# Merge weights of an attention layer made for pairs of tiles instead of single tiles

**Profiler page.** The page is one execution under the profiler, slowest core; times in us unless marked ns, Lnnn a source line. Parts: engine busy times, 40 slices in busy tenths (PEclk is TensorE's granted clock), DMA queues, the critical chain, the costliest instruction groups (busy, mean ns, idle before and its releaser), DMA issues.

```text
span 2227.8 us, 43164 instructions
## 1 busy us (share of the span) xinstructions
PE 2171.4 (97%) x16008; PEld 2022.9 (91%) x16019; DVE 1536.4 (69%) x2375; ACT 988.5 (44%) x1868; POOL 480.2 (22%) x674
## 2 busy tenths in 40 slices
PE   7999999999999999999999999999999999999998
PEld 7999999999999977777777887598999999999998
DVE  4778888887656677365463777676888888875554
ACT  4655555555434533122121444455555555554342
POOL 1002223222200145053251220010122233221000
PEclk8999999999999999999999999999999999999999
DMA  6225777788985522222232797631467777889764
GB/s 188 86 83 162 200 207 189 190 216 214 295 258 180 171 94 81 100 81 95 95 104 103 244 285 195 188 124 48 129 171 206 208 192 200 205 228 318 213 193 140
DMA packets 243995, 383.28 MB, mean 172 GB/s; under 512 B 21736, under 2 KB 117784, under 8 KB 241971
## 3 DMA queue, kind: packets, MB, share of 16 engines
q1 hardware_dynamic: 207778, 284.24, 39.5%
q0 software_dynamic: 31328, 92.66, 19.1%
q10 hardware_dynamic: 4760, 4.68, 0.6%
HBM read 303.65 MB, written 173.98 MB: 214 GB/s over the span
## 4 chain that ended last, share of the span: by engine, by line
PE 91%; DVE 4%; DMA 3%; ACT 2%; issue 1%; SPq 0%; ACTq 0%; POOL 0%; DVEq 0%; POOLq 0%
PE ps L1233 38%; PE ps L1323 20%; PE ps L2065 6%; PE ps L2067 6%; PE ps L2066 6%; PE ps L2297 2%; PE ps L2710 2%; PE ps L2270 1%; DMA kvt<-kvs 1%; PE ps L2281 1%; PE ps L418 1%; PE ps L2237 1%; PE ps L853 1%; PE ps L2059 1%; PE ps L2060 1%; PE ps L479 1%
## 5 line engine op out<-in xcount | busy, mean ns | idle before, releaser
L1233 PE MATMUL ps<-hT,w 128*128 128x258 f32 x2752 | 462.1, 285 | 4.2 <-DVE w L1075 2.3
L1233 PEld LDWEIGHTS ps<-hT,w 128*128 128x128 f32 x2752 | 388.1, 191 | 5.1 <-DVE w L1075 2.7
L1233 PE MATMUL ps<-lT,w 128*128 128x258 f32 x1376 | 278.2, 284 | 0.0
L1233 PE MATMUL ps<-hB,w 128*128 128x258 f32 x1344 | 231.7, 284 | 3.7 <-DVE ub L1434 3.7
L2065 PE MATMUL ps<-wq,xh 128*128 128x512 f32 x576 | 227.7, 395 | 0.9 <-DVE wq L1892 0.9
L2067 PE MATMUL ps<-wq,xl 128*128 128x512 f32 x576 | 227.4, 395 | 0.0
L2066 PE MATMUL ps<-wq,xh 128*128 128x512 f32 x576 | 226.9, 394 | 0.0
L1233 PEld LDWEIGHTS ps<-lT,w 128*128 128x128 f32 x1376 | 215.2, 191 | 0.0
L1323 PE MATMUL ps<-gdh,wda 128*128 128x258 f32 x1184 | 198.9, 284 | 0.0
L1233 PEld LDWEIGHTS ps<-hB,w 128*128 128x128 f32 x1344 | 193.1, 192 | 4.1 <-DVE ub L1434 4.1
L1323 PE MATMUL ps<-gdh,wdb 128*128 128x258 f32 x1152 | 193.4, 284 | 0.0
(11 more groups left out here) (338 smaller groups left out, 4839.2 us busy)
## 6 DMA issues: line engine op xcount, KB each, us to landing
stage<-in_w_up SPq DMA_DIRECT2D x176, 256.0 KB, 3.8
wsum<-in_w_down POOLq DMA_DIRECT2D x132, 256.0 KB, 5.4
gs<-cb SPq DMA_DIRECT2D x44, 516.0 KB, 6.7
stage<-wsum SPq DMA_DIRECT2D x88, 256.0 KB, 3.0
tsum<-gs POOLq DMA_DIRECT2D x66, 258.0 KB, 7.4
tsum<-gneg POOLq DMA_DIRECT2D x66, 258.0 KB, 7.9
stage<-in_w_down SPq DMA_DIRECT2D x58, 256.0 KB, 3.1
stage<-in_w_kv SPq DMA_DIRECT2D x24, 512.0 KB, 3.9
```

Of the source, the lines that this page charges most:

```text
L1233: mm = pe.matmul(ps[:, bank + c, 0:HB], w, m[:, c * HB:(c + 1) * HB], start=(first and i == 0), stop=(i == len(parts) - 1), skip_group_che ...
```

**Timings so far.**

| | before |
|---|---|
| median of 3 runs | 2228.45 us |
| lowest and highest run | 2225.63 and 2229.6 us |
| the profiled execution | 2229.66 us, span 2227.8 us |
| TensorE (PE) busy | 2171.4 us, 97% |
| VectorE (DVE) busy | 1536.4 us, 69% |
| ScalarE (ACT) busy | 988.5 us, 44% |
| GpSimd (POOL) busy | 480.2 us, 22% |
| mean granted TensorE clock | 0.986 of full speed |
| matmuls of the output projection (L2710) | first at 1462.2 us, last at 1514.2 us |

**Computes.**

```python
for g, (win, dil) in enumerate(ATTN_GROUPS):      # three groups
    ...
    outs.append(o)                                # B, T, 8 heads, 64
    lses.append(lse)                              # B, T, 8 heads
wts = jax.nn.softmax(jnp.stack(lses, axis=0), axis=0)
o = jnp.sum(wts[..., None] * jnp.stack(outs, axis=0), axis=0)
return jnp.einsum('bte,ed->btd', o.reshape(B, T, HEADS_PER_GROUP * HEAD_DIM).astype(q.dtype), w_o)
```

**Patch.** The buffer `ow` of the small weight tensors grows from two tiles to four. `first`, `exps` and the weight part of `second` (now `weights_of`) act on two tiles at once. The places of these steps, and of ScalarE's `middle` and `hi`, in the engines' lists change too. The semaphore `mg_v` now counts ten for a pair instead of seven for a tile.

```diff
-        ow = sb("ow", [P, 2, 4, GROUPS * HEADS], F32, r1)
+        ow = sb("ow", [P, 4, 4, GROUPS * HEADS], F32, r1)
...
-        MG = 7
+        MG = 10
...
+            def first(u):
+                nm = of_pair(u, slice(QW, QW + HEADS))
+                for t in (2 * u, 2 * u + 1):
+                    v.wait_ge(mg_in[t % 4], 16 * (t // 4 + 1))
+                if u >= 2:
+                    v.wait_ge(mg_p, 2 * u - 2)
+                    v.wait_ge(mg_v, MG * (u - 1))
+                nc.vector.tensor_reduce(pair(u, 0)[:, :, 0:8], nm.rearrange("p t g h -> p t h g"), AX.X, ALU.min).then_inc(mg_a, 1)
+                v.wait_ge(mg_a, 2 * u + 1)
+                nc.vector.tensor_tensor(by_group(pair(u, 1)), every_group(pair(u, 0)[:, :, 0:8]), nm, ALU.subtract).then_inc(mg_a, 1)
+
+            def weights_of(u):
+                n = MG * u
+                den = of_pair(u, slice(QW + HEADS, OW))
+                e, ed, w = (pair(u, i) for i in (1, 2, 3))
+                v.wait_ge(mg_e, u + 1)
+                nc.vector.tensor_tensor(by_group(ed), by_group(e), den, ALU.mult).then_inc(mg_v, 1)
+                v.wait_ge(mg_v, n + 1)
+                nc.vector.tensor_reduce(pair(u, 0)[:, :, 8:16], ed.rearrange("p t (g h) -> p t h g", g=GROUPS), AX.X,
+                                        ALU.add).then_inc(mg_v, 1)
+                v.wait_ge(mg_v, n + 2)
+                nc.vector.reciprocal(pair(u, 0)[:, :, 16:24], pair(u, 0)[:, :, 8:16]).then_inc(mg_v, 1)
+                v.wait_ge(mg_v, n + 3)
+                nc.vector.tensor_tensor(by_group(w), by_group(e), every_group(pair(u, 0)[:, :, 16:24]), ALU.mult).then_inc(mg_v, 1)
...
             first(0)
             for t in range(8):
-                if t < 7:
-                    first(t + 1)
+                if t % 2 == 0:
+                    weights_of(t // 2)
                 second(t)
+                if t % 2 and t < 7:
+                    first(t // 2 + 1)
                 if t == 0:
                     dve_diagonal(v, 1)
                 if t >= 2:
...
+            exps(0)
             for t in range(8):
-                exps(t)
-                if t:
-                    middle(t - 1)
-                if t >= 2:
-                    hi(t - 2)
+                middle(t)
+                if t >= 1:
+                    hi(t - 1)
+                if t % 2 and t < 7:
+                    exps(t // 2 + 1)
                 if t == 3:
                     samples()
                 if t == 3:
                     act.wait_ge(sm_st, 14)
                     split_wo(3)
-            middle(7)
-            hi(6)
             hi(7)
...
             def turn(t):
-                pe.wait_ge(mg_v, MG * (t + 1))
+                pe.wait_ge(mg_v, MG * (t // 2) + 7 + 3 * (t % 2))
                 pe.wait_ge(mg_p, t + 1)
```

More of the change, by code:

```diff
@@ L2521, in dve_merge, with pair @@
         def dve_merge(v):
[L2522 to L2525, removed]
-                if t >= 2:
[L2527 to L2533, removed]
+            def pair(u, i):
+                return ow[:, 2 * (u % 2):2 * (u % 2) + 2, i, :]
@@ new lines, in of_pair, with by_group, every_group @@
+            def of_pair(u, cols):
+                return om[:, 2 * (u % 2):2 * (u % 2) + 2, :, cols]
+            def by_group(t):
+                return t.rearrange("p t (g h) -> p t g h", g=GROUPS)
+            def every_group(t):
+                return t.unsqueeze(2).to_broadcast([P, 2, GROUPS, HEADS])
+            def first(u):
[8 more added lines that the diff above has]
+                nc.vector.tensor_tensor(by_group(pair(u, 1)), every_group(pair(u, 0)[:, :, 0:8]), nm, ALU.subtract).then_inc(mg_a, 1)
@@ L2539, in second @@
             def second(t):
[L2540 to L2556, removed]
+                b, n = t % 2, MG * (t // 2) + 4 + 3 * (t % 2)
+                w = ow[:, t % 4, 3, :]
+                v.wait_ge(mg_v, MG * (t // 2) + 4)
                 if t >= 2:
@@ L2560, in second @@
                 nc.vector.tensor_tensor(**weighted(ot[:, b, 1, :], om[:, t % 4, 2, 0:QW], w[:, 16:24])).then_inc(mg_v, 1)
-                v.wait_ge(mg_v, n + 6)
+                v.wait_ge(mg_v, n + 2)
                 nc.vector.tensor_tensor(ot[:, b, 0, :], ot[:, b, 0, :], ot[:, b, 1, :], ALU.add).then_inc(mg_v, 1)
@@ L2630, in act_merge, with exps @@
         def act_merge(act):
[L2631 to L2634, removed]
+            def exps(u):
+                act.wait_ge(mg_a, 2 * u + 2)
+                e = ow[:, 2 * (u % 2):2 * (u % 2) + 2, 1, :]
+                nc.scalar.activation(e, e, ACT.Exp).then_inc(mg_e, 1)
             def hi(t):
@@ L2640, in middle @@
             def middle(t):
-                act.wait_ge(mg_v, MG * t + 4)
+                act.wait_ge(mg_v, MG * (t // 2) + 4)
                 for h in range(HEADS):
                     row = om[:, t % 4, 1, h * HD:(h + 1) * HD]
-                    ins = nc.scalar.activation(row, row, ACT.Copy, scale=ow[:, t % 2, 3, 8 + h:9 + h])
+                    ins = nc.scalar.activation(row, row, ACT.Copy, scale=ow[:, t % 4, 3, 8 + h:9 + h])
                 ins.then_inc(mg_p, 1)
```

**Estimate beforehand.** The prediction took TensorE, 97% busy, to bound the kernel. Turn 5, net of the opening's gain, the later turn 4 and the vanished load wait, came 1.7 us late, with nothing won back: 2230.3 us, range 2227.3 to 2234.0.

**After the run.** New time over old: 1.0022, so close to no change.

The changed kernel takes 2233.41 us (median of 20 runs, 2229.42 to 2239.35). The kernel before, run beside it, takes 2229.02 us (20 runs, 2224.83 to 2236.48). The ratio is 1.0022, with a 95% interval of 1.0013 to 1.0030: the change costs 2.9 to 6.7 us. The profiled execution of the changed kernel took 2232.8 us, with a span of 2230.9 us and a mean granted clock of 0.984.

A forecast was written before the change was run, and what follows sets the result against it.

The forecast's parts named there:

- ScalarE's new order: Middle of the merge: ScalarE evicts turn 2 before samples and split, VectorE waits for both, turn 4 starts 2.8 us later.
- the opening: Start of the merge: first turn (TensorE's transposition of a tile) some 0.4 us later; second, samples and turn 2 0.7 earlier.
- the wait for the load of tile 6: Ahead of turn 5: TensorE's wait of 1.05 us goes, so net turn 5 comes 1.7 us late.
- nothing later would win the time back: After turn 5: VectorE stays ahead of TensorE, so the 1.7 us stay lost.
- a second stretch of half clock: Behind a new gap of about 3.5 us ahead of turn 4: possible half clock over projection work, about 3 us more.
- The other side: Turns 2 and 3 run at full clock because the opening is tighter; gives back some 3 us, ending at 2227 us.

**Why the prediction was right in its direction and low in its size.**

The main cause: ScalarE works its list in order, and the change put the high-part eviction of turn 2, which must wait for TensorE, ahead of the sample eviction and the split of the last quarter of `w_o`. VectorE needs those before it makes the weights of tiles 4 and 5. TensorE stood 4.31 us ahead of the transposition of tile 4, where it had stood 0.34. With the sample eviction and the split put behind the eviction of turn 2 in the kernel before, and nothing else changed, the wait was 4.37 us and the ratio to before 1.0018 (1.0008 to 1.0028), against 1.0022 (1.0013 to 1.0030) for the change. With the pairs kept and the order taken back, the wait was 0.85 us and the ratio 1.0009 (0.9997 to 1.0021); with the pairs kept and only the sample eviction and the split taken ahead again, 2.14 us and 1.0000 (0.9988 to 1.0011). Over all runs the order costs about 1.8 us of waiting, and the half clock that followed the wait about 1.6 us more, by two profiles with and without it. The Trainium skill says the same of the queue ("TensorE: Matmul & The Clock Gate", section "Architectural detail: the array is 16× 32×32, not 1× 128×128"): ScalarE and VectorE take instructions strictly in order. The trace agrees: ScalarE stood 6.10 us for the eviction while the data of the split lay ready.

The forecast was 2230.3 us, at most 2234.0, most likely within 0.2% of before. That is 1.85 us above the 2228.45 us of the three runs that it started from; 1.7 us of it were worked out, and the rest has no term. The measured 2233.41 us lies inside the range, near the top, 4.4 us above the kernel before, and the ratio of 1.0022 fell on the "slower" side, which had been given a chance of 0.14. Point by point:

- That ScalarE's new order would hold the split and the weights of tiles 4 and 5, and with them turn 4: the path was right, and its length nearly so. From the start of the eviction of turn 2 to the start of turn 4 it took 6.06 us (1455.95 to 1462.01), where the forecast had 6.3 and the kernel before 2.86 (1457.60 to 1460.46). But turn 4 was to come 2.8 us late (the forecast's own times give 2.7), and it came 4.3 us late, since turn 2 hadn't come early.
- That the opening would bring the second turn and the samples 0.7 us earlier: this step failed. Turn 0 started 0.73 us later after the first load, as every kernel with pairs showed (10.47 to 10.53 against 9.74 and 9.78 us), where 0.4 had been said. Turn 1 then had to wait for turn 0 itself, which took 2.65 us as half of it ran at half clock. It came 0.23 us earlier, the samples 0.53 us later, and turn 2, after a long stretch at half clock, 1.44 us later. That is why turn 4, too, came later than forecast. In the profile of the kernel with pairs and ScalarE's order taken back, where these turns ran at full clock, the samples came 0.48 us earlier: the gain exists, but it is small and the clock can eat it.
- That the wait for the load of tile 6 ahead of turn 5 would go, so that turn 5 comes 1.7 us late: the wait went, and over all runs the time with the clock taken out rose by 1.8 us, from 2194.2 to 2196.0. That this is so near 1.7 is partly luck, as the gain of the opening was smaller than forecast and the path to turn 4 shorter. In the profile turn 5 came 4.7 us late: 1.4 from turn 2, 2.9 from turn 2 to 4 and 0.4 behind turn 4, where 1.0 less waiting met the half clock. That nothing later would win the time back was right: the projection ended 4.6 us late.
- That the gap might bring a second stretch of half clock, some 3 us more: the mechanism was right, its likelihood too low and its size too high. It came in both profiles that have a gap of over 4 us there unfilled, this one and the one of the kernel before with its split held back, and neither with the gap filled nor in the two where it was 0.85 and 2.14 us; each is one profile. Its cost is about 1.6 us: with 36 matmuls that nobody needs in the gap, turn 4 ran at a granted clock of 1.00 instead of 0.54, and the way to turn 5 took 3.76 us instead of 5.38. It belonged in the sum, and was left as a risk.
- The other side, turns 2 and 3 at full clock and some 3 us given back, came in small part: the clock was full from 1455.4 us, for the end of turn 2 and for turn 3, but half over most of turn 2, and in turns 0 and 1 besides.

The Trainium skill describes this cost on the same page ("TensorE: Matmul & The Clock Gate", section "HAM oscillation — how this bites in real kernels"): where TensorE stands idle long enough between batches of matmuls, the next batch starts at half clock, again and again. The gap ahead of turn 4 agrees, 4.30 us idle and then 0.54 granted. In the opening a shorter wait had either outcome: 2.80 us ahead of turn 0 in the changed kernel were followed by half clock 1 us later, and 2.86 us in the kernel with pairs and ScalarE's order taken back were not.

What stays open: why the clock fell in the opening in the profiles of four of the six kernels and not in the other two (it isn't the pairs alone: the kernel before with its split held back has the opening of the kernel before, with a wait of 2.11 us against 2.07, and its clock fell there where the other's did not), why it fell once more behind the projection (0.67 and then 0.50 from 1523 to 1527 us, about 1.3 us on the chain) in three of the six, and how much of the 4.4 us between the medians is such chance. Waiting and the stretch behind the gap give 1.8 + 1.6 = 3.4 us. Whether the pairs cost anything of their own isn't settled by times: with the clock taken out, the two kernels with pairs and the split ahead took 2194.4 and 2194.5 us against 2194.2 before, which leaves room for at most about 1 us. The trace shows 0.73 us at turn 0, and, once the order is taken back, a wait of 2.18 us ahead of turn 6 for the load of tile 7, which the second tile of a pair brings in.

**What to carry to other kernels.**

In an engine's list, an instruction that waits for the slowest partner holds all that is behind it: before an eviction is moved up, look at what stands behind it and who needs that. Where dense work follows an idle gap on TensorE as long as the one here (4.3 us), count it twice, once for the wait and once for the half clock behind it. If it can't be closed, try matmuls that nobody needs in it; here they won back 1.6 us in that stretch. To judge changes of some tenths of a per cent, multiply each run's span by its granted clock: over ten or more runs that product shows the waiting nearly by itself, and for the kernel before its runs spread by 1.5 us (standard deviation) where the times spread by 2.6.

**What the runs showed of the hardware that I had not expected.**

- 36 matmuls of 256 columns, 4.49 us of work, made the changed kernel faster: the mean loss to the clock was 32.6 us with them and 36.3 us without, and the ratio to before 1.0001 (0.9991 to 1.0011) instead of 1.0022 (1.0013 to 1.0030).
- Much of the spread between runs of one kernel goes with the clock: of the changed kernel's 20 runs the fastest (2229.42 us) had a mean granted clock of 0.987, the slowest (2239.35 us) 0.980, and with the clock multiplied out their standard deviation falls from 2.8 to 1.6 us.
- The clock doesn't fall behind idle time alone. In all six profiles it also fell during or right behind the samples' small matmuls of 4 columns, at about 1452.2 us before and 1448.6 us after, though the profile counts TensorE as busy there.
